# Per-tile queries, reordered rounds and six slots for gathered rows in a one-layer hybrid block

## The chip, the cores and the metric

The kernel runs on one core of a Trainium2 chip. Its engines are TensorE (PE; its weight loads are listed apart as PEld), VectorE (DVE), ScalarE (ACT), GpSimd (POOL, here the issuer of gathers) and SyncE (SP, here the issuer of all other DMAs). The metric is the device time of one execution in microseconds. Everything is fp32.

## The reference

One layer on 512 latent tokens of width 1024, with 256 context tokens ahead of them:

```python
pl = modulate(rmsnorm(h, norm_mix_g), m[:, 0], m[:, 1]) @ w_in
# column groups: A convolution, B chunked MLP, C bidirectional SSD, D bidirectional RWKV-7
h = h + m[:, 2] * (jnp.concatenate([y_a, y_b, y_c, y_d], -1) @ w_out)
f = modulate(rmsnorm(h, norm_ffn_g), m[:, 3], m[:, 4])
h = h + m[:, 5] * peer_ffn(f, wq, k1, k2, u_tab, v_tab)

def block(fb):                       # 128 tokens; 8 heads, 128 keys a side, top 16
    q = (fb @ wq).reshape(128, 8, 2, 128)
    s1 = einsum('thd,kd->thk', q[:, :, 0], k1); s2 = einsum('thd,kd->thk', q[:, :, 1], k2)
    v1, i1 = top_k(s1, 16); v2, i2 = top_k(s2, 16)
    top, pos = top_k(v1[..., :, None] + v2[..., None, :], 16)      # of 256
    idx = i1 * 128 + i2 at pos;  gate = softmax(top)
    act = gelu(einsum('thkd,td->thk', u_tab[idx], fb)) * gate
    return einsum('thk,thkd->td', act, v_tab[idx])
```

`u_tab` and `v_tab` have 16384 rows of 1024 numbers. The output is a final RMSNorm of h.

## The kernel before, in words

The program is written out by hand as one queue of instructions for each engine; semaphores (`sem`, and `bank_full`/`bank_free` for the eight banks of PSUM, taken by `take` and awaited by `full`) tie them together. Each engine runs its queue strictly in the order of the code, so the order in the text is the order of the work.

*Group D.* The tokens are cut into chunks of 128. For the two scan directions d and chunks q = 0 to 5 the loop `for q in range(NTILE + 1)` builds a triangular inverse by levels (`chunk_products`, `level_first`, `level_second`, `corner_first`, `corner_second` on TensorE, with masks on VectorE that raise `inv{d}` and copies on ScalarE that raise `invR{d}`), while the chunk before, r = q - 1, goes through `state_reads` (product Z, copied by ScalarE at L1263), `solved` (SA) and `chunk_results`.

*Scores.* The products of wq with the keys are formed first, `wp{hh}{q}`: 16 blocks of wq, already transposed, come through a ring of three (`wqr`), and ScalarE copies the result to `Wp` (L1309). A tile of 128 tokens then has its scores by `scores(i, n)`: 4 blocks of 512 columns, each 8 products over the width. The output projection `mixed_out(i)` and the transposes of f stand between them.

*Experts.* Tiles 0 and 1 fetch the rows that they need: the loop over p on VectorE and on GpSimd gathers one row for each of 128 tokens at a time (0.52 MB) from `peer_u` (`dot_product`, L2022) and, `LAG` = 24 positions later, from `peer_v` (`accumulate`, L2036), through `ROWS_IN` slots. Tiles 2 and 3 are dense: TensorE runs all of `peer_ut` past them, two tiles of the table for each m (`expert_dots(m)`, 64 of them, copied out with the GELU at L1345), then all of `peer_v` (`expert_sum(i)`, 128 of them). Table tiles come through a ring of three (`ring`). The dense gates are blended by TensorE from two one-hot factors in 128 blocks of four tokens: VectorE makes the first (L1979, L2013) and multiplies the blend into the gates (L1988), ScalarE makes the second by `distances` (L1353) and `one_hot_e2` (L1359). `route(i)` is the selection of the top 16 on VectorE, some 150 operations a tile; its softmax exponential is ScalarE's `softmax_exp` (L1334), for which VectorE waits (`exp_ready`, L1957).

What sets the order around the change is a handful of numbers: `route_ops(p)` (route operations in position p), `GATES_FROM` (the position in which the gates begin; one block a position after that), and `EXPS_AT`, `DOTS_AT`, `GATE_DOTS_AT` (behind which of its copies ScalarE makes an exponential or a GELU of row dots). SP's queue holds the loads in the order of the text.

## Time and profile before

| | |
|---|---|
| time, median of 3 runs | 2157.28 us (2153.08 to 2159.46) |
| time of the profiled execution | 2155.07 us |
| its span, first to last instruction | 2153.3 us |
| busy: PE, PEld, DVE, ACT, POOL | 1879.2, 1261.0, 1377.0, 535.5, 619.4 us |
| TensorE's mean granted clock | 0.927 |
| DMA | 477.59 MB, mean 222 GB/s |
| gathers, peer_u and peer_v | 256 and 256, 7.9 and 7.8 us from issue to landing |
| tables, peer_ut and peer_v | 128 and 128 loads of 512 KB |

Busy time is an average over stages: the page's slices of 54 us show DMA at 1 to 2 tenths for most of the first half and at 8 or 9 from 1070 us on, while TensorE is at 9 nearly everywhere. An fp32 product of the program appears as two matmul instructions. Releasers in brackets name what ended an engine's idle time; an engine's queue (DVEq, ACTq) is named when a semaphore was raised from it.

### The profile page before, as it was taken

How to read it: one execution, taken by the hardware profiler on the slowest of the kernel's cores; microseconds unless marked ns; L12 is line 12 of the kernel's file. 1: busy time of each engine (PE TensorE's matmuls, PEld its weight loads, DVE VectorE, ACT ScalarE, POOL GpSimd, SP SyncE). 2: the span in 40 equal slices, each digit the busy share in tenths (PEclk: the TensorE clock that was granted, in tenths of full speed). 3: DMA queues.
4: the chain of work that ended last, by engine and by line, in shares of the span. 5: the costliest groups of instructions: out<-in, count | busy, mean ns of one | idle time of the engine just before them, and what ended most of it. 6: DMA issues, size and time to landing. Idle time of an engine off the chain costs nothing.

```text
span 2153.3 us, 27972 instructions
## 1 busy us (share of the span) xinstructions
PE 1879.2 (87%) x10564; PEld 1261.0 (59%) x10564; DVE 1377.0 (64%) x2785; ACT 535.5 (25%) x1195; POOL 619.4 (29%) x518
## 2 busy tenths in 40 slices
PE   5799989956888878989998959999999899979991
PEld 2367656215777775434886848999955455434440
DVE  1370844664444422476999998887868778756667
ACT  1300321423222232011101124555444444100000
POOL 0000000000000000002254556566645565545453
PEclk8898999977898979999999979999999999989996
DMA  9121101521000025014898979999999899999995
GB/s 391 32 69 40 40 30 35 200 79 51 2 2 2 2 92 192 10 35 151 267 364 312 403 290 349 380 374 360 375 346 358 322 348 364 377 409 400 399 400 218
DMA packets 126837, 477.59 MB, mean 222 GB/s; under 512 B 14304, under 2 KB 15200, under 8 KB 123632
## 3 DMA queue, kind: packets, MB, share of 16 engines
q0 software_dynamic: 73728, 268.47, 32.8%
q1 hardware_dynamic: 52976, 207.34, 26.3%
q8 instruction: 84, 1.38, 0.3%
q14 instruction: 49, 0.40, 0.1%
HBM read 469.45 MB, written 6.31 MB: 221 GB/s over the span
## 4 chain that ended last, share of the span: by engine, by line
PE 49%; DVE 23%; DMA 17%; issue 5%; ACT 5%; POOL 2%; SPq 1%; DVEq 0%; ACTq 0%; POOLq 0%
PE psum L365 48%; DMA arena<-in_peer_u,idxG 8%; DMA arena<-in_peer_v,idxG 6%; DVE arena L2022 3%; DVE arena L2036 3%; POOL arena L1427 2%; DVE arena L1555 1%; DVE arena L1755 1%; DMA arena<-in_pos 1%; ACT arena L1077 1%; DVE arena L1756 1%; DVE arena L1954 1%; DVE arena L1951 1%; PE psum L368 1%; DMA arena<-in_wqT 1%
## 5 line engine op out<-in xcount | busy, mean ns | idle before, releaser
L365 PE MATMUL psum<-arena 64*64 64x64 f32 (+7 forms) x10346 | 1849.3, 356 | 208.2 <-DVEq L1449 49.2
L365 PEld LDWEIGHTS psum<-arena 128*128 128x128 f32 (+2 forms) x10346 | 1233.7, 181 | 817.4 <-issue 535.9
L1427 POOL DMA_INDIRECT arena<-in_peer_u,idxG x256 | 334.7, 1308 | 1349.3 <-DVEq L1449 981.4
L2036 DVE SCALAR_TENSOR_TENSOR arena<-arena 128x1024 f32<-128x1024 f32 x254 | 325.0, 1280 | 69.1 <-DMA arena<-in_peer_v,idxG 63.5
L2022 DVE CUSTOM_DVE_ANT_0 arena<-arena 128x1024 f32<-128x1024 f32 x256 | 312.8, 1222 | 85.8 <-DMA arena<-in_peer_u,idxG 84.6
L1427 POOL DMA_INDIRECT arena<-in_peer_v,idxG x256 | 284.2, 1110 | 156.4 <-DVE arena L2022 97.5
L1353 ACT ACTIVATE arena<-iota,arena 128x128 f32<-128x128 f32 x512 | 163.2, 390 | 8.4 <-DVEq L1449 5.4
L1359 ACT ACTIVATE arena<-arena 128x512 f32<-128x512 f32 x128 | 91.4, 714 | 132.1 <-PE psum L365 132.1
L1988 DVE TENSOR_TENSOR arena<-arena,psum 128x256 f32<-128x256 f32 x128 | 53.4, 417 | 71.6 <-PE psum L365 71.3
L1345 ACT ACTIVATE arena<-psum 128x512 f32<-128x512 f32 x64 | 37.0, 596 | 209.8 <-PE psum L365 209.7
L1340 ACT ACTIVATE arena<-arena 128x16 f32<-128x16 f32 x16 | 3.4, 213 | 336.4 <-DVE arena L2022 336.4
L1755 DVE COPY_PREDICATED arena<-levels,psum 128x256 f32<-128x256 uint8 x60 | 26.7, 444 | 73.3 <-PE psum L365 71.5
L1271 ACT ACTIVATE arena<-psum 128x256 f32<-128x256 f32 x60 | 23.0, 384 | 136.0 <-PE psum L365 136.0
L1979 DVE TENSOR_TENSOR arena<-iota,arena 128x256 f32<-128x256 f32 x128 | 53.7, 420 | 0.0
L2013 DVE TENSOR_TENSOR arena<-arena 128x256 f32<-128x256 f32 x128 | 53.5, 418 | 0.1
L368 PE MATMUL psum<-arena 128*128 128x128 f32 x218 | 32.7, 304 | 20.4 <-DVEq L1449 12.2
L368 PEld LDWEIGHTS psum<-arena 128*128 128x128 f32 x218 | 27.5, 155 | 28.7 <-DVEq L1449 15.5
L1743 DVE TENSOR_TENSOR arena<-psum,arena 128x128 f32<-128x128 f32 x24 | 7.0, 292 | 55.0 <-PE psum L365 51.5
L1538 DVE TENSOR_TENSOR arena<-psum,arena 128x48 f32<-128x48 f32 x1 | 0.2, 207 | 64.6 <-PE psum L365 64.6
L1533 DVE SCALAR_TENSOR_TENSOR arena<-arena 128x512 f32<-128x512 f32 x60 | 39.8, 742 | 0.0
L1328 ACT ACTIVATE arena<-psum 128x512 f32<-128x512 f32 x16 | 9.6, 597 | 107.0 <-PE psum L365 107.0
L1555 DVE SCALAR_TENSOR_TENSOR arena<-arena 128x256 f32<-128x256 f32 (+1 forms) x48 | 27.5, 615 | 0.8
(213 smaller groups left out, 811.3 us busy)
## 6 DMA issues: line engine op xcount, KB each, us to landing
arena<-in_peer_ut SPq DMA_DIRECT2D x128, 512.0 KB, 6.5
arena<-in_peer_v SPq DMA_DIRECT2D x128, 512.0 KB, 6.8
arena<-in_ada_w SPq DMA_DIRECT2D x16, 1024.0 KB, 5.1
arena<-in_w_in SPq DMA_DIRECT2D x25, 512.0 KB, 3.5
arena<-in_ada_w SPq DMA_DIRECT2D x4, 2048.0 KB, 13.2
arena<-in_wqT SPq DMA_DIRECT2D x16, 512.0 KB, 4.3
h_scratch<-arena SPq DMA_DIRECT2D x8, 512.0 KB, 5.8
arena<-in_peer_u,idxG POOLq DMA_INDIRECT x256, 7.9
```

Of the source, the lines that this page charges most:

```text
L365: return pe.matmul(o, l, r, start=start, stop=stop, **k)
L368: return pe.transpose(o, i, mat(IDENT))
L1353: a.do(act(away[n % 2][:, c, :], iota128[:, :], ACT.Abs, scale=-1.0, bias=idxT[a_tile][:, 1, t + c:t + c + 1]))
L1359: act(O2[n % 2].rearrange("p t j -> p (t j)"), away[n % 2].rearrange("p t j -> p (t j)"), ACT.Relu, scale=-1.0, bias=one_c).then_inc(sem(" ...
L1427: e.indirect_dma_start(rows_in[row % ROWS_IN], None, table, bass.IndirectOffsetOnAxis(ap=idxG[:, tile, c:c + 1], axis=0))\
L1555: v.do(stt(dst, src, w, dst, ALU.mult, ALU.add))
L1755: v.do(e.copy_predicated(q4(Xc[d]), mask_rows(1 - d, lv, 4), bank(b)[:, 0:256].rearrange("p (n c) -> p n c", c=Q)))
L1979: v.do(tt(x, bc(iota128[:, lo:lo + HALF].unsqueeze(1), shape), bc(idxT[a][:, 0, c:c + BLK_T].unsqueeze(2), shape), ALU.is_equal))
L1988: tt(x, x, bank(b)[:, 0:BLK_T * HALF].rearrange("p (t j) -> p j t", t=BLK_T), ALU.mult)\
L2013: weigh(*operands).then_inc(sem("o1_ready"), 1)
L2022: e.tensor_tensor_reduce(x, x, f_tok[p // P], 1.0, 0.0, ALU.mult, ALU.add, dots[:, p // 16 % 3, p % 16:p % 16 + 1]).then_inc(sem("row_used ...
L2036: stt(acc, x, w, acc, ALU.mult, ALU.add).then_inc(sem("row_used"), 1)
```

## The change

- Group D: `state_reads` of chunk q moves from the head of the next round to this round's end, between `corner_first` and `corner_second`, and ScalarE's copy Z moves with it; `chunk_results` of direction 0 now stands ahead of `level_first` of direction 1.
- Scores: the products `wp` are gone. Each tile forms its queries (`queries(i, n)`, four blocks of 32 products of 128x128x128, copied by ScalarE to `qT`) and multiplies them by the keys (`scores(i, n)`, 4 products a block). wq comes untransposed in 16 loads, eight when the rounds are over, eight behind the load of h.
- Gathered rows have six slots, the first factors a ring of two (it was four), the second factors a ring of three in which the distances are rectified in place (there were two rings of two, and the distances of block n + 1 were made ahead of block n's rectification).
- The numbers: gates from 62 instead of 66; from p = 42 four route operations a position, where there were six to p = 55 and then five; the exponential of route 1 behind dense pair 37 instead of 27, and the row GELUs some two to five steps later.

```diff
-ROWS_IN = 5
+ROWS_IN = 6
...
-O1_RING = 4
+O1_RING = 2
+O2_RING = 3
...
-GATES_FROM = 66
+QUERY_ORDER = (0, 1, 2, 3)
+GATES_FROM = 62
...
-EXPS_AT = {0: 2, 10: 3, 27: 1}
-DOTS_AT = {1: 0, 8: 1, 18: 2, 28: 3, 37: 4, 44: 5, 52: 6, 59: 7}
-GATE_DOTS_AT = {6: 8, 22: 9, 38: 10, 54: 11}
+EXPS_AT = {0: 2, 10: 3, 37: 1}
+DOTS_AT = {1: 0, 8: 1, 18: 2, 28: 3, 39: 4, 46: 5, 54: 6, 61: 7}
+GATE_DOTS_AT = {11: 8, 27: 9, 43: 10, 59: 11}
...
             for q in range(NTILE + 1):
                 r, building = q - 1, q < NTILE
-                for d in range(2):
-                    if r >= 0:
-                        state_reads(r, d)
...
                     for d in range(2):
                         corner_first(q, d)
                     for d in range(2):
+                        state_reads(q, d)
+                    for d in range(2):
                         corner_second(q, d)
...
-            pe.wait_ge(sem("keys"), 32)
-            for hh in range(16):
-                w_loads = len(range(hh % 3, len(COL_TILES), 4))
-                pe.wait_ge(sem(f"w_slot{hh % 3}"), 16 * (w_loads + hh // 3 + 1))
-                for q in range(2):
-                    b = take(pe, f"wp{hh}{q}", 2 + (2 * hh + q) % 4)
...
+            def queries(i, n):
+                b = take(pe, f"q{i}{n}", n + (0 if i == 2 else 4))
+                if i == 0:
+                    pe.wait_ge(sem(f"wq{n // 2}"), 16 * 8)
+                for hh in range(4 * n, 4 * n + 4):
+                    for k in range(KT):
+                        rows_of = fTg[i][:, k, :] if i < 2 else fT[:, k, (i - 2) * P:(i - 1) * P]
+                        last = mm(bank(b)[:, hh % 4 * P:(hh % 4 + 1) * P], wq[:, hh, k, :], rows_of, k == 0, k == KT - 1)
+                give(last, b)
...
             def scores(i, n):
+                pe.wait_ge(sem("q_ready"), 4 * QUERY_ORDER.index(i) + n + 1)
                 b = take(pe, f"s{i}{n}", n + (0 if i == 2 else 4))
-                for k in range(KT):
-                    rows_of = fTg[i][:, k, :] if i < 2 else fT[:, k, (i - 2) * P:(i - 1) * P]
-                    last = mm(bank(b), rows_of, Wp[:, k, n * 512:(n + 1) * 512], k == 0, k == KT - 1)
+                for hh in range(4 * n, 4 * n + 4):
+                    last = mm(bank(b)[:, hh % 4 * P:(hh % 4 + 1) * P], qT[i][:, hh, :], keysT[:, hh % 2, :])
                 give(last, b)
...
             sp.wait_ge(sem("d_rounds"), 1)
-            for hh in range(16):
-                if hh >= 3:
-                    b, k = use_of[f"wp{hh - 3}1"]
-                    sp.wait_ge(bank_full[b], k)
-                ld(wqr[hh % 3], A["wqT"][hh], f"w_slot{hh % 3}")
+            for hh in range(8):
+                ld(wq[:, hh, :, :], A["wq"][hh], f"wq{hh // 8}")
             sp.wait_ge(sem("y_done"), 4)
...
             def distances(n):
                 a_tile, t = divmod(n % NBLK * BLK_T, P)
-                if n >= 2:
-                    e.wait_ge(sem("o2_ready"), n - 1)
+                if n >= O2_RING:
+                    full(e, f"blend{n - O2_RING}")
...
             def second_factor(n):
-                if n + 1 < 2 * NBLK:
-                    distances(n + 1)
-                    a.all_but(BLK_T)
-                else:
-                    a.sync()
+                distances(n)
+                a.sync()
                 one_hot_e2(n)
...
             def route_ops(p):
-                return 8 if p < LAG else 6 if p < 56 else 5
+                return 8 if p < LAG else 6 if p < 42 else 4
```

Three places show the moved instructions. The first is TensorE at the end of a round, before; `invR` rows are `corner_second`, `d_KAR` rows the state reads:

```order
L365 MATMUL psum<-arena 64x64 [waits bank_free1,invR0]
L365 MATMUL psum<-arena 64x64 x3
L365 MATMUL psum<-arena 64x64 [waits bank_free3,invR1]
L365 MATMUL psum<-arena 64x64 x3
L365 MATMUL psum<-arena 128x128 [waits d_state0,d_vt,d_KAR0,bank_free6]
L365 MATMUL psum<-arena 128x64 x2
```

and now:

```order
L367 MATMUL psum<-arena 128x128 [waits d_state1,d_vt,d_KAR1,bank_free7]
L367 MATMUL psum<-arena 128x64 x2
L367 MATMUL psum<-arena 128x128
L367 MATMUL psum<-arena 128x64 x2
L367 MATMUL psum<-arena 64x64 [waits bank_free1,invR0]
L367 MATMUL psum<-arena 64x64 x3
```

The reads of both directions have passed ahead of `corner_second`; what follows `corner_second` is now the next chunk's first product.

The second is TensorE behind the last transposes of group D, before (the `wp` products, then `mixed_out(0)`; 32 blocks of `wp` in all):

```order
L368 MATMUL psum<-arena 128x128 x3
L365 MATMUL psum<-arena 128x128 [waits bank_free2,w_slot0,keys]
L365 MATMUL psum<-arena 128x128 x3
L365 MATMUL psum<-arena 128x128 [waits bank_free3]
L365 MATMUL psum<-arena 128x128 x3
L365 MATMUL psum<-arena 128x128 [waits bank_free4,w_slot1]
```

and now, from the same transposes:

```order
L370 MATMUL psum<-arena 128x128 x3
L367 MATMUL psum<-arena 128x512 [waits keys,bank_free0,y_done,w_out]
L367 MATMUL psum<-arena 128x512 x7
L367 MATMUL psum<-arena 128x512 [waits bank_free1]
L367 MATMUL psum<-arena 128x512 x7
```

`mixed_out` has moved up to the transposes. Behind it, where a tile had four score blocks of 8 products of 512 columns, it has four query blocks of 32 products of 128 columns and four score blocks of 4.

The third is ScalarE around the first exponential, before (L1328 copies scores):

```order
L1328 ACTIVATE arena<-psum 128x512 [waits act_done,bank_full0,h2_saved]
L1328 ACTIVATE arena<-psum 128x512 [waits act_done,bank_full1]
L1334 ACT_TABLE_LOAD [waits act_done]
L1334 ACTIVATE arena<-arena 128x128 [waits top_ready]
L1328 ACTIVATE arena<-psum 128x512 [waits act_done,bank_full2]
```

and now (L1333 copies queries, L1327 scores, L1347 is the exponential):

```order
L1333 ACTIVATE arena<-psum 128x512 [waits act_done,bank_full0,h2_saved]
L1333 ACTIVATE arena<-psum 128x512 [waits act_done,bank_full1]
L1333 ACTIVATE arena<-psum 128x512 [waits act_done,bank_full2]
L1333 ACTIVATE arena<-psum 128x512 [waits act_done,bank_full3]
L1327 ACTIVATE arena<-psum 128x512 [waits act_done,bank_full0]
L1327 ACTIVATE arena<-psum 128x512 [waits act_done,bank_full1]
L1347 ACT_TABLE_LOAD [waits act_done]
L1347 ACTIVATE arena<-arena 128x128 [waits top_ready]
```

The exponential keeps its place behind the second score block of tile 2, and four copies of queries now stand ahead of it.

## Rows read from the trace of the kernel before

**Rows 1.** The page's chain that ended last, share by engine.
```profile
PE 49%; DVE 23%; DMA 17%; issue 5%; ACT 5%; POOL 2%; SPq 1%; DVEq 0%; ACTq 0%; POOLq 0%
```

**Rows 2.** The timeline, 655 to 712: start us, us, engine, line, [idle before <-releaser].
```profile
658.23 0.67 PE L365 MATMUL psum<-arena 64*64 64x64 f32 x8 [1.70 <-ACTq L1045]
...
659.67 11.68 PE L365 MATMUL psum<-arena 64*64 64x64 f32 x144 [0.77 <-ACTq L1045]
...
666.13 0.39 ACT L1263 ACTIVATE arena<-psum 128x256 f32<-128x256 f32 x1 [2.17 <-PE psum L365]
...
672.52 11.41 PE L365 MATMUL psum<-arena 64*64 64x64 f32 x152 [1.17 <-DVEq L1449]
...
707.94 4.39 PE L365 MATMUL psum<-arena 64*64 64x64 f32 x22 [0.42 <-ACTq L1045]
```

**Rows 3.** The timeline, 765 to 880, the key products and w_out.
```profile
773.66 44.38 SPq L922 DMA_DIRECT2D arena<-in_wqT  x16
...
792.07 1.22 DVE L1835 TENSOR_TENSOR arena<-arena 128x1024 f32<-128x1024 f32 x1
...
809.90 7.78 PE L365 MATMUL psum<-arena 128*128 128x128 f32 x64 [0.66 <-DMA arena<-in_wqT]
...
814.00 0.60 ACT L1309 ACTIVATE arena<-psum 128x512 f32<-128x512 f32 x1 [0.30 <-PE psum L365]
...
818.09 0.91 SPq L922 DMA_DIRECT2D arena<-in_w_out  x2
...
827.44 27.73 PE L365 MATMUL psum<-arena 128*128 128x512 f32 x64 [1.84 <-DMA arena<-in_w_out]
```

**Rows 4.** The timelines of TensorE and VectorE, 855 to 1110 and 925 to 990.
```profile
929.52 30.60 PE L365 MATMUL psum<-arena 128*128 128x512 f32 x64 [8.83 <-ACTq L1045]
...
980.55 0.28 DVE L1957 TENSOR_REDUCE arena<-arena 128x8 f32<-128x128 f32 x1 [23.54 <-ACTq L1045]
```

**Rows 5.** The timelines of ScalarE and TensorE, 860 to 1290.
```profile
1268.51 0.31 ACT L1334 ACTIVATE arena<-arena 128x128 f32<-128x128 f32 x1 [38.05 <-DVEq L1449]
...
1286.87 1.97 PE L365 MATMUL psum<-arena 128*128 128x64 f32 x8 [21.75 <-DVE arena L2013]
```

**Rows 6.** Windows: busy us of PE, PEld, DVE, ACT, POOL; clock, DMA, GB/s.
```profile
1165.00:1230.00 65.00, 63.89 (x294) 55.03 (x293) 62.35 (x189) 6.67 (x12) 38.80 (x31) 1.00 0.99 385
...
1850.00:2107.00 257.00, 238.93 (x552) 101.16 (x551) 160.83 (x192) 2.44 (x6) 132.22 (x125) 0.97 1.02 401
2107.00:2130.00 23.00, 0.90 (x3) 0.07 (x1) 18.03 (x15) 0.00 (x0) 14.82 (x12) 0.63 0.81 286
```

**Rows 7.** Lines L1979 and L1345: ns min/median/max, first and last start.
```profile
L1979 DVE TENSOR_TENSOR arena<-iota,arena x128: 412/420/456, 1285.9 to 1845.5; 128x256 f32<-128x256 f32 x128
...
L1345 ACT ACTIVATE arena<-psum x64: 572/597/641, 1026.2 to 1566.9; 128x512 f32<-128x512 f32 x64
```

**Rows 8.** Waits of 1567 to 1850, then of 1850 to 2108: us, times, longest.
```profile
ACT arena L1359 <- PE psum L365: 107.5, 48, 3.6
...
POOL arena L1427 <- DVE arena L2036: 65.0, 54, 1.9
...
PEld psum L365 <- DMA arena<-in_peer_v: 51.5, 57, 15.7
```

**Rows 9.** Groups by form (busy us, mean ns), then L2036 until 1285.9.
```profile
L365 PEld LDWEIGHTS psum<-arena 128*128 128x128 f32 x6394 | 1080.1, 200 | 659.0 <-issue 455.9 <-DMA arena<-in_peer_v 51.5 <-DVE arena L2013 26.9
...
L2036 DVE SCALAR_TENSOR_TENSOR arena<-arena 128x1024 f32<-128x1024 f32 x254 | 325.0, 1280 | 69.1 <-DMA arena<-in_peer_v,idxG 63.5 <-issue 2.6 <-DVE arena L2029 0.5
L2022 DVE CUSTOM_DVE_ANT_0 arena<-arena 128x1024 f32<-128x1024 f32 x256 | 312.8, 1222 | 85.8 <-DMA arena<-in_peer_u,idxG 84.6 <-DVE arena L2048 0.2
...
L1951 DVE TENSOR_TENSOR arena<-arena 128x1024 f32<-128x1024 f32 x16 | 19.6, 1224 | 0.4
...
L1882 DVE FIND_INDEX8 i<-v,arena 128x8 uint32<-128x128 f32 x64 | 17.1, 285 | 0.0
...
L2036 DVE SCALAR_TENSOR_TENSOR arena<-arena x42: 1262/1268/1285, 1086.3 to 1277.4; 128x1024 f32<-128x1024 f32 x42
```

More of the change, by code:

```diff
@@ L104 @@
 NROW = 532
[L106 removed]
+IDENT, LT, LE, GT, GE, TRI, EYE, ONES, BLK = range(9)
 NMAT = 9
@@ L838, in _ @@
             pe.wait_ge(sem("fT_ready"), 2)
-            for n in range(4):
-                scores(0, n)
+            all_scores(0)
             mixed_out(2)
@@ L1287, in _ @@
                 for d in range(2):
+                    b = full(e, f"Z{q}{d}")
+                    a.step(act(Zs[d], bank(b)[:, 0:256], ACT.Copy))
+                    free(b)
+                    signal(f"d_Z{d}")
+                for d in range(2):
                     b = full(e, f"C{q}{d}")
@@ L1372, in _ @@
             transposed_rows(0)
-            for n in range(4):
-                scores(0, n)
+            all_scores(0)
             ffn_std(2)
@@ L1377, in _ @@
             transposed_rows(1)
-            for n in range(4):
-                scores(1, n)
+            all_scores(1)
             for i in (2, 3):
```

98 lines of the change are left out of this document (48 added, 50 removed).

## The prediction

> **What bounds the kernel now.** I read five views in this order: the page with its chain, the chain in order of time, the timelines of single stretches, the windows, and the waits. The chain reaches the end by turns of TensorE (49%), VectorE (23%) and DMA (17%) [rows 1]: no one engine is the bound, so each stage has to be read alone. In order of time there are five.
>
> (1) Until 773 us TensorE and VectorE hand the rounds of group D to one another. At a round's end TensorE waits 1.70 and 0.77 us for ScalarE around the two `corner_second`, then runs the state reads ahead of the next chunk's products, and later waits 1.17 us for the second direction's `inv`; the next round comes 48.3 us on (659.67, 707.94) [rows 2]. (2) From 773.66 to 827.44 stand the key products `wp` and the wait for w_out: SP sends `in_wqT` for 44.38 us and only then w_out [rows 3]. (3) Then TensorE forms the scores. VectorE ends route 0 early, but waits 23.54 us, to 980.55, for the softmax exponential, which ScalarE runs only behind the second score block of tile 2 [rows 4]; the first gathered row is therefore issued at about 982. (4) Dense dots beside routes: VectorE is 96% busy and DMA 99% at 385 GB/s in 1165 to 1230, and at 1286.87 TensorE has stood 21.75 us for its first gate block [rows 5, 6]. From 1285.9 to 1845.5 there is one gate block for each position p of the gather loop, so p cannot run ahead of TensorE [rows 7]. (5) In 1850 to 2107 DMA is 1.02 busy at 401 GB/s and TensorE waits for the v table; after it rows alone come, and some 20 us of sums follow the last [rows 6, 8].
>
> **1. Rounds.** No product is added or taken away. The state reads now fill the two waits, 1.70 + 0.77 = 2.47 us a round. The second read's copy comes 2.17 + 0.39 = 2.56 us after the first's [rows 2], so the pair is longer (some 5 us) than the waits, and `corner_second` comes later by the rest; `solved` needs that only after the chunk products, so it stays hidden. `chunk_results` of direction 0 now stands ahead of the second `level_first`: 1.17 us. Five rounds x 3.64 = 18, and 1 or so for the last: **-19 us**. As bounds I take 5 (ScalarE's queue has the Z copies ahead of C and of `fresh`, for which VectorE may then wait) and 26 (the reads hidden whole in later rounds).
>
> **2. The key products go.** `y_done` falls at 793.3 (last product at 792.07 plus 1.22); w_out is issued at 818.09 and TensorE starts 9.35 us later [rows 3]. Without the ring of wqT SP stands at `y_done` in time: eight `wq` loads, 4.2 MB, take some 13 us at 320 GB/s or more and are issued 20 us ahead. Start: 793.3 + 0.5 + 9.35 = 803.1 instead of 827.4, **-24 us**. The h load is still issued behind w_out, with the same distance to VectorE; the other half of wq (4.2 MB) lies behind it and is wanted by the third query block, some 50 us later.
>
> **3. Queries for each tile.** Before, a tile took 64 instructions of 512 columns, 27.7 us [rows 3]. Each fp32 product is two instructions, so a tile now has 256 + 32 of 128 columns. The key products had the same shape: 64 in 7.78 us, 0.122 each; the ScalarE copy of each 8 follows the one before after 0.30 + 0.60 us, 0.112 each [rows 3]. I take 0.117: 33.7 us and 0.5 for the hand-over, +6.5 a tile. Up to the exponential: two tiles, 13, and of the third 256 + 16 instructions (31.8) in place of 32 (13.8), 18; route 0 starts 22 us later against the transposed rows, so `residual(3)` and the gap of 8.83 us [rows 4] grow by some 2. In all **+33** to the first gather and +28 to the first dense dot: gathers start 19 + 24 - 33 = **10 us earlier**, dots 15.
>
> **4. The gates start earlier.** p is 24 plus the accumulations so far, one of which is a plain product: 43 before 1285.9, p = 67 [rows 9]; p = 42 was at 1168. Until there VectorE has the same work, so 1158. Then it has 4 route operations a p, not 6 (5 from p = 56). That helps little: of 385 GB/s TensorE's two tiles of 0.52 MB per 6.9 us take 152, and some 250 are left for two rows a p (1.05 MB), 4.1 us: 21 p, 86 us, p = 63 at 1244. The first block stood at p = 67 and now stands at 63, 1245 instead of 1286: **-41 us**. TensorE has its 33rd pair of dots at about 1004 + 33 x 6.9 (32 instructions of half of rows 3's 0.433) + 9 for a wait on ScalarE that stays = 1241, just then, and ScalarE no longer stops at pair 27 for 38.05 us [rows 5]; that exponential has gone to pair 37. What is late next is VectorE. In 17 positions it has 17 x 2.58 (1.22 + 1.28 and 0.08 to read the sum), 16 blocks x 1.26, 50 light route operations x 0.21 to 0.29 and 12 x 1.22 [rows 7, 9]: 90 to 94 us, where TensorE wants 70 (64 blocks in the 280 us to 1566.9 [rows 7], 4.37 each). **+20**, bounds 5 and 45. The sums begin 21 us earlier.
>
> **5. Ring of three, factor in place.** ScalarE's block is four distances and a rectification in a row, some 2 us of 4.4; in 1567 to 1850 it waited 107.5 us for TensorE [rows 8]. The first factor's comparison now waits for the blend for which the product behind it waited anyway: 0.42 us later on VectorE, with 6.8 us of dots on TensorE meanwhile. Both at 0; if that cover goes, up to 0.42 x 128 = 54 us. ScalarE's stops for row dots come one p earlier against the blocks: -3. The gates end 24 us earlier.
>
> **6. The last stretch.** Blocks begin 4 positions earlier, so at their end 8 more rows are left: 4.2 MB at 401 GB/s, +10.5. Six row slots to the table ring's three give the gathers a larger share of a full DMA and TensorE a smaller one; the total is what it is. Once TensorE was done, rows alone came at 286 GB/s for 23 us [rows 6], of which about 7 go. Bounds: 0 from the slots, or all that the first rival gives.
>
> Sum: -24 + 10.5 - 7 = -21 from the profiled execution's 2155.1 (span 2153.3 and 1.8 around it): 2134. The median of the three runs lies 2.2 higher: **2136 us**.
>
> DMA is at 401 GB/s where it is full [rows 6]. The Trainium skill, "DMA: Bandwidth & Descriptors", section "Measured (HBM→SBUF, 128 partitions, SWDGE, issued from GpSimd)", has 425 for one transfer of 16 MB; by it the last 110 MB would take 259 us and not 274, an estimate that no row here reaches.
>
> **Rivals.** *Slots were the bound (faster).* In 1850 to 2107 GpSimd issued 125 rows, one each 2.06 us, so five slots go round in 10.3. If that round holds with six, a row comes each 1.71 us, and the last 146 rows take 250 us, not 283: 2103. For it: GpSimd waits 65.0 us there for accumulations to free a slot. Against: DMA 1.02 busy, and TensorE waiting 51.5 us for the same DMA [rows 6, 8].
>
> *The gain is lost at VectorE (no change).* If the 17 positions that hold both routes and gates cost 110 us and not 92, or the shorter ring of first factors shows at 0.15 us a block: 2155. For it: VectorE was 96% busy at 1165. Against: what it must do there adds up to 94 at most.
>
> *Queries are bound by weight loads (slower).* The 848 query and score instructions ahead of the first gather each carry a new 128x128 weight, and loads of that shape have a mean of 200 ns [rows 9]. At 0.20 each they cost 170 us for the 99 taken, +70: 2206. It decides from 0.142 us an instruction, (21 + 99) / 848. Against: the key products, with the same loads, at 0.112 to 0.122 [rows 3].
>
> The Trainium skill, "TensorE: Matmul & The Clock Gate", section "LDWEIGHTS (loading the stationary operand)", gives 107 ns for 128 columns, and its section "The mechanism" hides a load only behind a product in other rows of the array; with a pass of some 53 ns that is an estimate of 0.160, +36 us, 2172. By that rule the trace disagrees: its 0.122 is below.
>
> **How the numbers follow.** Forecast 0.55, with a range of its own from the bounds of steps 1, 3, 4 and 6 of 2118 to 2152; slots 0.22 (2090 to 2118); no change 0.12 (2150 to 2164); slower 0.11, of which 0.04 near 2172. Low and high, 2097 and 2161, leave out the far part of the slots and the slow case. A measurement tells 0.3%, 6.5 us, from no change. Slots and nearly all of the forecast are faster than that, 0.76; same 0.12, slower 0.12.
>
> **What would show it.** Step 1: TensorE's wait of 1.70 us gone and a round of 44.6 us. Step 2: w_out issued right behind `y_done`, near 775. Step 3: a tile's queries and scores in 34 us, the first gather near 972. Step 4: the first block near 1245, TensorE then waiting for VectorE until about 1335, and no ScalarE wait at pair 27. Step 6: DMA full to the end and TensorE ending after 2085. It would be wrong with queries at over 0.14 us an instruction, with TensorE idle before the first block as now, or with rows at under 2 us each while DMA stays at 400.

## The result, and the profile after

The changed kernel takes 2097.19 us (median of 4, 2086.53 to 2102.43), the kernel before, measured beside it, 2158.37 (2153.08 to 2161.47): a ratio of 0.9713 with a 95% interval of 0.9669 to 0.9756, 61 us faster where 21 were forecast. The profiled execution of the changed kernel is its fastest: 2086.53 us, span 2084.7.

Stage by stage, from profiled execution to profiled execution:

| | before | after | difference | forecast |
|---|---|---|---|---|
| rounds end (first load of wq issued) | 773.66 | 733.68 | -40.0 | -19 |
| from there to the first dense copy | 252.5 | 246.2 | -6.3 | +4 |
| first to last dense copy | 540.7 | 531.3 | -9.4 | -6 |
| from there to the last gate block | 278.6 | 263.1 | -15.5 | -3 |
| from there to the end of the span | 307.8 | 310.4 | +2.6 | +3.5 |

The five differences add up to the 68.6 us between the spans. The rounds, the stretch behind them and the sums with gates are 10 us or more from the forecast. The page's chain of the changed kernel stands against [rows 1]:

```profile
PE 54%; DVE 21%; DMA 13%; ACT 6%; issue 4%; POOL 2%; SPq 1%; DVEq 0%; ACTq 0%; POOLq 0%
```

TensorE's share of the chain has grown by 5 points, and those of DMA and VectorE have shrunk by 4 and 2. The timeline of TensorE through a round of the changed kernel, against [rows 2]:

```profile
603.68 0.95 PE L367 MATMUL psum<-arena 64*64 64x64 f32 x40 [1.05 <-ACTq L1043]
605.09 13.39 PE L367 MATMUL psum<-arena 64*64 64x64 f32 x224 [0.46 <-ACTq L1043]
618.81 3.76 PE L367 MATMUL psum<-arena 64*64 64x64 f32 x88 [0.33 <-DVEq L1451]
...
638.39 4.78 PE L367 MATMUL psum<-arena 64*64 64x64 f32 x56
644.22 0.94 PE L367 MATMUL psum<-arena 64*64 64x64 f32 x40 [1.05 <-ACTq L1043]
645.63 4.54 PE L367 MATMUL psum<-arena 64*64 64x64 f32 x80 [0.46 <-ACTq L1043]
```

The waits of 1.70 and 1.17 us are gone, 1.05 and 0.46 are left, and the next round comes after 40.54 us (605.09 to 645.63). The waits that could go are 3.64 us; this round is 7.7 shorter, the four others, from transpose to transpose, 4.8 to 5.5. What is missing stands in the windows (busy us of PE, PEld, DVE, ACT, POOL; then granted clock, DMA share, GB/s), in the third number from the right. Before, behind the waits of [rows 2]:

```profile
656.00:659.00 3.00, 1.21 (x21) 0.94 (x17) 0.62 (x2) 2.53 (x6) 0.00 (x0) 0.97 0.00 0
659.00:662.00 3.00, 2.33 (x14) 2.21 (x15) 0.00 (x0) 2.30 (x8) 0.00 (x0) 0.50 0.02 5
662.00:665.00 3.00, 3.00 (x16) 3.00 (x16) 0.00 (x0) 0.77 (x3) 0.00 (x0) 0.50 0.00 0
665.00:669.00 4.00, 4.00 (x89) 3.76 (x88) 1.11 (x5) 0.39 (x1) 0.00 (x0) 0.50 0.01 4
669.00:672.00 3.00, 2.35 (x31) 2.14 (x30) 2.31 (x10) 1.15 (x3) 0.00 (x0) 0.99 0.01 3
672.00:675.00 3.00, 2.48 (x22) 2.36 (x23) 0.41 (x1) 0.39 (x1) 0.00 (x0) 0.58 0.00 0
```

and after, in the same place of a round:

```profile
605.00:610.00 5.00, 4.91 (x86) 4.74 (x86) 3.57 (x14) 1.88 (x5) 0.00 (x0) 1.00 0.01 3
610.00:620.00 10.00, 9.57 (x163) 8.98 (x163) 2.66 (x8) 1.15 (x3) 0.00 (x0) 1.00 0.01 2
...
640.00:646.00 6.00, 4.49 (x97) 4.21 (x98) 0.70 (x3) 4.68 (x14) 0.00 (x0) 1.00 0.00 0
```

0.50 is TensorE's lower level of 1.2 GHz, 1.00 the upper one of 2.4. Before, it ran the ten microseconds behind the wait of 0.77 us at the lower level, and part of those behind the wait of 1.17; after, none in this round. The Trainium skill, "TensorE: Matmul & The Clock Gate", section "HAM oscillation — how this bites in real kernels", describes a kernel whose engine falls back to the half clock at every recurring gap. The rows above agree in kind, with 0.50 behind the gaps, but not in size: there each gap is a wait for DMA of some 3 to 5 us, and here 1.70 and 0.77 us were followed by the fall.

The largest single piece lies behind the last round, where only the reads and results of the last chunk are left. The first window is from before, behind the waits of 1.70 and 0.77 us; the second is from after, where the reads have moved ahead:

```profile
753.00:774.00 21.00, 19.05 (x96) 18.61 (x96) 1.12 (x3) 3.54 (x10) 0.00 (x0) 0.53 0.00 1
```

```profile
720.00:734.00 14.00, 11.68 (x117) 11.13 (x115) 2.38 (x7) 5.90 (x14) 0.00 (x0) 1.00 0.01 2
```

From the last transposes of the rounds to their end it took 24.1 us before and 14.2 after, a quarter of the 40. Over the five rounds and this piece TensorE has the same 3676 instructions, before and after:

```profile
526.62:773.66 247.04, 212.50 (x3676) 193.94 (x3672) 96.85 (x262) 61.85 (x154) 0.00 (x0) 0.86 0.01 2
```

```profile
525.20:733.68 208.48, 186.54 (x3676) 168.78 (x3672) 96.93 (x262) 61.87 (x154) 0.00 (x0) 0.98 0.01 3
```

So 26.0 of the 38.6 us between them are the same instructions run faster, at a mean granted clock of 0.98 instead of 0.86, and 12.6 are waits that went.

The key products, w_out, and a tile's queries, against [rows 3] and [rows 4]: SP's queue and TensorE, then VectorE and GpSimd.

```profile
733.68 3.98 SPq L924 DMA_DIRECT2D arena<-in_wq  x8
753.60 0.80 SPq L924 DMA_DIRECT2D arena<-in_w_out  x2
...
759.65 29.66 PE L367 MATMUL psum<-arena 128*128 128x512 f32 x64 [9.69 <-DMA arena<-in_w_out]
...
868.26 34.56 PE L367 MATMUL psum<-arena 128*128 128x128 f32 x288 [8.83 <-ACTq L1046]
...
941.52 0.29 DVE L1959 TENSOR_REDUCE arena<-arena 128x8 f32<-128x128 f32 x1 [45.76 <-ACTq L1046]
...
943.57 1.08 POOL L1429 DMA_INDIRECT arena<-in_peer_u,idxG  x1 [942.40 <-DVEq L1451]
```

VectorE's wait of 45.76 us is for the softmax exponential of route 0, twice the 23.54 of [rows 4].

The gates and the dense copies by line (ns min/median/max, first and last start), against [rows 7]:

```profile
L1981 DVE TENSOR_TENSOR arena<-iota,arena x128: 375/425/496, 1212.7 to 1774.3; 128x256 f32<-128x256 f32 x128
...
L1358 ACT ACTIVATE arena<-psum x64: 579/597/641, 979.9 to 1511.2; 128x512 f32<-128x512 f32 x64
```

The timelines of TensorE and ScalarE in the sums with gates:

```profile
1512.02 187.18 PE L367 MATMUL psum<-arena 128*128 128x512 f32 x696 [0.89 <-ACT arena L1358]
...
1563.30 0.22 ACT L1353 ACTIVATE arena<-arena 128x16 f32<-128x16 f32 x1 [10.08 <-DVE arena L2024]
1629.09 0.21 ACT L1353 ACTIVATE arena<-arena 128x16 f32<-128x16 f32 x1 [10.09 <-DVE arena L2024]
```

ScalarE still stops for row dots, four times, but TensorE works through these two without a gap and has one of 0.42 us behind the third. In the kernel before each of its four stops was followed by one:

```profile
1601.81 0.21 ACT L1340 ACTIVATE arena<-arena 128x16 f32<-128x16 f32 x1 [11.39 <-DVE arena L2022]
...
1603.90 67.70 PE L365 MATMUL psum<-arena 128*128 128x64 f32 x248 [2.16 <-issue]
...
1677.00 72.33 PE L365 MATMUL psum<-arena 128*128 128x64 f32 x256 [5.39 <-issue]
```

The windows behind the longest of these gaps, in the kernel before:

```profile
1676.00:1680.00 4.00, 3.00 (x10) 2.51 (x11) 1.02 (x3) 3.94 (x11) 0.08 (x1) 0.50 0.95 387
1680.00:1684.00 4.00, 4.00 (x7) 1.58 (x7) 2.41 (x4) 2.02 (x6) 2.49 (x2) 0.64 0.14 27
```

The clock is at 0.50 there, and the DMA falls to 27 GB/s right behind it. The other three gaps were milder: behind the one that ends at 1603.90 the clock was 0.57 (1604 to 1608), behind the last two it stayed at 1.00, and in the 4 us behind each of the three DMA had 352 GB/s or more. The last stretch after, against [rows 6]:

```profile
1790.00:2020.00 230.00, 210.75 (x471) 87.51 (x472) 147.38 (x180) 0.65 (x3) 121.59 (x114) 0.96 1.02 408
2020.00:2045.00 25.00, 18.27 (x42) 7.19 (x40) 18.87 (x18) 1.79 (x3) 14.37 (x14) 0.97 1.01 391
2045.00:2062.00 17.00, 0.00 (x0) 0.00 (x0) 14.50 (x12) 0.00 (x0) 8.72 (x8) 0.50 0.82 303
```

### The profile page after: what moved, and what is told of

The parts are those of the page before. It is cut to its first block, busy times and chain, and to the rows that moved or that the text cites. A ratio compares the mean times of both kernels' runs of the same rounds, so it can differ in the third digit from the quotient of the medians.

```text
span 2084.7 us, 29114 instructions
## 1 busy us (share of the span) xinstructions
PE 1837.9 (88%) x11204; PEld 1283.5 (62%) x11204; DVE 1372.0 (66%) x2785; ACT 529.7 (25%) x1179; POOL 642.9 (31%) x518
## 4 chain that ended last, share of the span: by engine, by line
PE 54%; DVE 21%; DMA 13%; ACT 6%; issue 4%; POOL 2%; SPq 1%; DVEq 0%; ACTq 0%; POOLq 0%
PE psum L367 53%; DMA arena<-in_peer_v,idxG 5%; DMA arena<-in_peer_u,idxG 5%; DVE arena L2024 3%; DVE arena L2038 2%; DMA arena<-in_peer_ut 2%; POOL arena L1429 2%; DVE arena L1557 1%; DVE arena L1757 1%; DMA arena<-in_pos 1%; ACT arena L1078 1%; DVE arena L1758 1%; DVE i L1896 1%; SPq L924 1%; DVE i L1884 1%
## 5 line engine op out<-in xcount | busy, mean ns | idle before, releaser
L367 PE MATMUL psum<-arena 64*64 64x64 f32 (+7 forms) x10986 | 1809.8, 339 | 181.3 <-DVEq L1451 42.4
L367 PEld LDWEIGHTS psum<-arena 128*128 128x128 f32 (+3 forms) x10986 | 1258.9, 176 | 726.3 <-issue 474.4
L1429 POOL DMA_INDIRECT arena<-in_peer_u,idxG x256 | 295.7, 1155 | 1110.9 <-DVEq L1451 942.4
L1429 POOL DMA_INDIRECT arena<-in_peer_v,idxG x256 | 346.6, 1354 | 301.4 <-DVE arena L2038 254.0
L370 PE MATMUL psum<-arena 128*128 128x128 f32 x218 | 30.6, 287 | 19.1 <-DVEq L1451 12.2
L370 PEld LDWEIGHTS psum<-arena 128*128 128x128 f32 x218 | 24.9, 145 | 27.6 <-DVEq L1451 15.5
L1333 ACT ACTIVATE arena<-psum 128x512 f32<-128x512 f32 x16 | 9.6, 597 | 112.5 <-PE psum L367 112.5
L1880 DVE MAX8 v<-arena 128x8 f32<-128x128 f32 x64 | 14.2, 281 | 33.3 <-ACTq L1046 32.5
## 6 DMA issues: line engine op xcount, KB each, us to landing
arena<-in_ada_w SPq DMA_DIRECT2D x4, 2048.0 KB, 14.1
```

What stands on the lines that cost most here:

```text
L367: return pe.matmul(o, l, r, start=start, stop=stop, **k)
L370: return pe.transpose(o, i, mat(IDENT))
L1429: e.indirect_dma_start(rows_in[row % ROWS_IN], None, table, bass.IndirectOffsetOnAxis(ap=idxG[:, tile, c:c + 1], axis=0))\
```

## The experiments

Two theories stood at the start. *Clock*: the rounds gained twice what their waits held because the waits pulled TensorE's clock down. *Waits only*: they gained what the waits held, and the rest belongs to another part of the change. For the sums: *position* (where ScalarE's stop for row dots stands) against *ring* (how many second factors are finished).

### The rounds

**The new order of the rounds alone, in the kernel before.**

```diff
-                for d in range(2):
-                    if r >= 0:
-                        state_reads(r, d)
...
                         corner_first(q, d)
+                    for d in range(2):
+                        state_reads(q, d)
...
-                if building:
-                    for d in range(2):
+                for d in range(2):
+                    if building:
                         level_first(q, d, 1)
-                for d in range(2):
                     if r >= 0:
                         chunk_results(r, d)
```

> The kernel before with the whole new order of the rounds and nothing else of the change. Theory clock: the two short waits of 1.70 + 0.77 us at a round's end let TensorE's granted clock fall to 0.50, and filling them keeps it at 1.00, so the rounds end as early as in the changed kernel, about 38 us sooner: 2157 becomes 2115 to 2125, the granted clock is 1.00 throughout a round, and a round takes 40.5 us. Theory waits only: what is gained is the idle time that the reads fill, 3.6 us a round, so 18 to 20 us: 2138, a round of 44.6 us; the rest of the 40 us seen would come from another part of the change. Either way what follows the rounds moves unchanged, since the end follows them one to one.

Measured: 2125.87 us (2119.96 to 2132.17), ratio 0.9857 (0.9833 to 0.9880); from median to median 31.5 us less. The rounds end at 739.19 and have the same 13.39 us row as the changed kernel. "Waits only" with its 2138 is out. The clock is not at 1.00 all the time, though: in the round at 571.54 the 184 instructions for which the changed kernel took 9.04 us took 13.48.

**Only the reads and their copies moved.**

```diff
                         corner_first(q, d)
+                    for d in range(2):
+                        state_reads(q, d)
                     for d in range(2):
                         corner_second(q, d)
```

> The kernel before with only state_reads and the Z copies moved to the round's end; chunk_results keeps its place, so the third wait, 1.17 us for inv of direction 1, stays or grows. Theory clock: the fall to 0.50 at the round's end (659 to 669) goes, the one behind the 1.17 us wait (0.58 and 0.85 in 672 to 678) stays: 28 to 32 us sooner, 2125 to 2130. Theory waits only: 2.47 us a round, 12 to 14 us sooner, 2144.

Measured: 2126.21 us (2120.16 to 2137.37), ratio 0.9839 (0.9806 to 0.9873), within the 2125 to 2130 of the clock theory: as far as the intervals tell, all of the rounds' gain is in this half.

**Only `chunk_results` ahead of the second `level_first`.**

> The kernel before with only chunk_results of direction 0 put ahead of level_first of direction 1. Theory clock: the 1.17 us wait goes and with it the fall behind it (about 2 us at a half clock a round), but the waits at the round's end and their fall to 0.50 stay: 8 to 16 us sooner, 2141 to 2149. Theory waits only: 1.17 us in each of five rounds, 6 us sooner, 2151.

Measured: 2147.26 us (2146.39 to 2152.62), ratio 0.9966 (0.9947 to 0.9986): 10 us less by the medians and 7 by the ratio. Four executions lie at 2146 to 2147 and three at 2152 to 2153, so this run does not decide between 2151 and 2141 to 2149. The waits of 1.70 and 0.77 are all there, the 1.17 is gone; the two halves alone add up to more than the whole.

**Dead work in the wait.** The sharpest test: nothing is moved, twelve products are added that nobody reads.

```diff
+                    take(pe, f"fill{q}", 6, 0)
+                    for _ in range(FILLER):
+                        last = mm(bank(6)[:, 0:Q], AR[0][:, 0, ORDER[0][q], 0, :], Bt[0][:, 0, 0:Q])
+                    give(last, 6)
                     for d in range(2):
                         corner_second(q, d)
```

> The kernel before in its old order, with twelve more products of 64 columns (24 instructions, some 1.5 to 2.5 us) that nobody reads between corner_first and corner_second of each round, where TensorE waits 1.70 us. Work is added and none is moved. Theory clock: without the 1.70 us of idling the clock stays at 1.00 through the 9 us behind it, which saves some 4.5 us a round against at most 0.8 us of delay: 15 to 25 us faster than before, 2132 to 2142, clock 1.00 there. Theory waits only: added work cannot help: no change to 5 us slower, 2157 to 2162.

Measured: 2139.25 us (2135.47 to 2145.12), ratio 0.9915 (0.9888 to 0.9942): 18 us faster with more work. TensorE's timeline of this kernel in one round:

```profile
653.54 11.76 PE L366 MATMUL psum<-arena 64*64 64x64 f32 x192
666.93 11.50 PE L366 MATMUL psum<-arena 64*64 64x64 f32 x152 [1.63 <-DVEq L1454]
```

and its windows:

```profile
653.00:660.00 7.00, 7.00 (x78) 6.63 (x76) 1.35 (x4) 5.15 (x13) 0.00 (x0) 1.00 0.01 2
660.00:667.00 7.00, 5.24 (x125) 4.83 (x125) 3.83 (x14) 2.58 (x7) 0.00 (x0) 1.00 0.02 4
667.00:672.00 5.00, 5.00 (x41) 4.93 (x42) 0.00 (x0) 0.38 (x1) 0.00 (x0) 0.66 0.00 0
```

The first wait is filled and the clock behind it is 1.00; behind the wait that was left, 1.63 us, it is 0.66. This round takes 44.8 us (608.74 to 653.54), that of [rows 2] 48.3. That is the largest gain of a round, and the other four gained 1.0 to 2.0 us. More than half of the 16.1 us by which the rounds end earlier, 8.6, lies behind the last round, in the piece that ran at 0.53 in the kernel before:

```profile
742.00:758.00 16.00, 14.94 (x150) 14.37 (x144) 2.85 (x8) 5.90 (x14) 0.00 (x0) 1.00 0.01 2
```

Work was added and the engine finished earlier, with the granted clock at 1.00 where it had been at 0.50 and 0.53; "waits only", which had 2157 to 2162, falls.

**The changed kernel with the old rounds.** The edit of the first experiment in reverse.

> The changed kernel with the rounds put back into their old order, all else as changed. Theory clock, parts independent: the rounds cost back what they saved alone, about 32 us: 2097 becomes 2125 to 2132. Rival, the rounds' gain is partly counted twice (something later gives it only together with the other parts, or hides it): 19 us or less, up to 2116, or over 40.

Measured: 2131.95 us (2128.71 to 2135.73), 34.8 above the changed kernel by the medians and 41 by the ratios to before (0.9902 and 0.9713, with intervals of some 7 and 9 us to either side): the rounds are worth 32 us alone and 35 to 41 with the rest, so they hardly depend on it.

**Dead work in the changed kernel's rounds.** Programs with the same new rounds had them end between 733.7 and 751.2 us, and the changed kernel's own executions lie 16 us apart. The reason is to be seen in a round of a run told of below, with a one-position edit far behind the rounds, in the timeline of TensorE and in the windows:

```profile
607.63 18.11 PE L367 MATMUL psum<-arena 64*64 64x64 f32 x224 [0.46 <-ACTq L1043]
```

```profile
607.00:612.00 5.00, 4.54 (x61) 4.31 (x57) 3.84 (x14) 1.49 (x4) 0.00 (x0) 0.59 0.02 3
612.00:617.00 5.00, 5.00 (x35) 4.76 (x35) 0.00 (x0) 0.77 (x2) 0.00 (x0) 0.50 0.00 0
```

The same 224 instructions take 18.11 us here and 13.39 elsewhere: the waits that are left, 1.05 and 0.46, still let the clock fall in some rounds. Seven dead products stand between `corner_first` and `state_reads`:

```diff
+FILLER = 7
...
+                    take(pe, f"fill{q}", 6, 0)
+                    for _ in range(FILLER):
+                        last = mm(bank(6)[:, 0:Q], AR[0][:, 0, ORDER[0][q], 0, :], Bt[0][:, 0, 0:Q])
+                    give(last, 6)
                     for d in range(2):
                         state_reads(q, d)
```

> The changed kernel with seven dead products of 64 columns (14 instructions, about 0.7 us) between corner_first and state_reads of each round, where the 1.05 us wait for ScalarE then shrinks to some 0.4. Theory clock: the fall that some rounds of some executions still show (18.1 instead of 13.4 us for the same 224 instructions) goes; the median comes to the fastest executions of the changed kernel, 2085 to 2092, with a narrow spread. Rival, the waits left are too short to matter and the added work shows: 2097 to 2102.

Measured: 2091.40 us, and four executions within 4.8 us (2089.12 to 2093.89) in place of 15.9. Its timeline of TensorE:

```profile
607.60 0.94 PE L368 MATMUL psum<-arena 64*64 64x64 f32 x40 [0.32 <-ACTq L1048]
609.01 13.39 PE L368 MATMUL psum<-arena 64*64 64x64 f32 x224 [0.47 <-ACTq L1048]
```

Each of its three full rounds has the 13.39. A shorter fall is left, 0.84 in 711 to 722, and the rounds end at 740.25, not ahead of the changed kernel's fastest. The spread is smaller as expected, over four executions each; that the time is lower is not shown, as the ratios to before, 0.9680 (0.9646 to 0.9713) and 0.9713 (0.9669 to 0.9756), overlap.

### Queries, slots and numbers

**Queries per tile alone, in the kernel before** (old rounds, five slots, old rings and numbers).

> The kernel before with the products wp replaced by queries for each tile (and wq loaded untransposed), with the old rounds, slots, rings and numbers. By the traces of before and after, w_out is issued 24 to 28 us sooner and the queries take 29 us back up to the first exponential: first gather where it was, first dense dot some 6 us sooner. Theory null: 2150 to 2158. Rival, the queries are a gain of their own, since fewer table tiles then wait or the rows meet fewer dots: 2140 or less. My own sum had +9 to the gathers.

Measured: 2157.33 us (2151.89 to 2165.17), ratio 1.0022 (1.0001 to 1.0042). w_out is issued at 791.90 instead of 818.09, and the exponential stands at 977.9 instead of 978.9. The exchange of the key products for queries is worth nothing at the end: the first gate block, which hangs on the rows, stands at 1282.3 against 1285.9.

**Five slots in the changed kernel.**

```diff
-ROWS_IN = 6
+ROWS_IN = 5
```

> The changed kernel with five slots for gathered rows instead of six. Theory DMA bound (the prediction's): the last stretch has the same bytes at the same rate, so at most the 7 us of step 6 come back: 2097 to 2104. Rival slots: rows come one each 2.06 us instead of 1.71, with 114 rows in the last stretch: 25 us or more slower, 2122 or over.

Measured: 2107.60 us (2101.73 to 2118.19), ratio to before 0.9763 (0.9739 to 0.9787), 10 us above the changed kernel, with intervals that overlap. From the last gate block to the end it takes 318.7 us, the changed kernel 310.4; its dense stage is longer too, 538.9 against 531.3, which neither theory had. Neither theory's number: somewhat more than 7, far from 25.

**Five slots and the old rings.**

```diff
-        O2 = [at(188 + 2 * i, BLK_T, P) for i in range(O2_RING)]
+        O2 = [at(188 + 2 * i, BLK_T, P) for i in range(2)]
+        O1 = [at(192 + i, BLK_T, HALF) for i in range(O1_RING)]
+        away = [at(196 + 2 * i, BLK_T, P) for i in range(2)]
```

> The changed kernel with five slots and, beside that, the old rings of the gates' factors (two distances, two second factors, four first factors). Against the run with five slots alone it is the worth of the new rings. Theory ring: the gaps of 2 to 5 us behind ScalarE's four stops return: 10 to 15 us slower than with five slots alone. Rival position: the stops lie late enough in the changed kernel, so within 3 us of the run with five slots alone.

Measured: 2107.25 us (2104.09 to 2107.81), ratio to before 0.9767 (0.9748 to 0.9785). Against five slots alone, 0.4 us: the new rings give nothing here but the room for the sixth slot. The sums with gates take 262.0 us with the old rings, 264.8 with the new ones and five slots, 263.1 in the changed kernel. The stretch behind them is 319.9 us, so with five slots two runs agree on 8 to 10 us there.

**All old numbers in the changed kernel.**

> The changed kernel with all of the old numbers: gates from 66, the old pace of the route, exponential at pair 27, row GELUs at the old places. Theory of the prediction, step 4: the first gate block comes 4 positions later, the last stretch has 8 rows less to fetch, and ScalarE stops again at pair 27 for over 30 us: 15 to 30 us slower, 2112 to 2127. Rival: the gates' start only moves work between VectorE and DMA, within 6 us: 2091 to 2103.

Measured: 2106.95 us (2099.61 to 2113.95), 9.8 above, which is between the two ranges. Three parts by the profile, each against the changed kernel: dense stage 541.7 us, +10.4; sums with gates 277.2, +14.1; last stretch 297.9, -12.5. The first gate block stands 259.2 us behind the first dense copy, before 259.7, after 232.8.

### The sums

**The row GELUs of the gate stage five positions later, in the kernel before.**

```diff
-GATE_DOTS_AT = {6: 8, 22: 9, 38: 10, 54: 11}
+GATE_DOTS_AT = {11: 8, 27: 9, 43: 10, 59: 11}
```

> The kernel before with GATE_DOTS_AT at {11, 27, 43, 59} alone: each of the four GELUs of row dots in the gate stage comes five positions of the row loop later. Theory position: ScalarE then finds the row dots finished, or nearly, instead of waiting 11.3 us four times, and TensorE loses neither the gaps of 2.16 to 5.39 us nor the clock behind them: 10 to 15 us faster, 2143 to 2148. Rival, ring: the stops come from VectorE's pace, the gaps from second factors that are too few: no change, 2157.

Measured: 2137.21 us (2136.24 to 2141.54), ratio 0.9917 (0.9885 to 0.9949), 18 us less by one line of numbers and more than either theory had. The sums with gates take 261.2 us, 17.4 less. ScalarE no longer waits for row dots there, and TensorE has no gap.

**One position later, in the kernel before** (`{7: 8, 23: 9, 39: 10, 55: 11}`).

> The kernel before with GATE_DOTS_AT {7, 23, 39, 55}: each of the four GELUs one position later than before, no more. Theory threshold: TensorE has some 10 us of finished factors and dots in hand when ScalarE stops; before, the stops last 11.2 to 11.6 us and just exceed it, one position (4.3 us) later they last about 7 and do not, so the four gaps and the clock behind them go as with five positions: 2137 to 2142. Rival gradual: one fifth of the 18 us, 2153.

Measured: 2140.53 us (2136.37 to 2143.15), ratio 0.9915 (0.9881 to 0.9948). One position gives what five give; the sums take 261.3 us. The stops and the stretch of TensorE that runs through them:

```profile
1567.79 282.69 PE L365 MATMUL psum<-arena 128*128 128x512 f32 x1036 [0.88 <-ACT arena L1345]
...
1601.42 0.22 ACT L1340 ACTIVATE arena<-arena 128x16 f32<-128x16 f32 x1 [6.67 <-DVE arena L2022]
1669.66 0.22 ACT L1340 ACTIVATE arena<-arena 128x16 f32<-128x16 f32 x1 [8.09 <-DVE arena L2022]
```

**One position earlier, in the changed kernel** (`{10: 8, 26: 9, 42: 10, 58: 11}`, the position of the row loop that the kernel before has).

> The changed kernel with each of those four GELUs one position earlier ({10, 26, 42, 58}). Theory position: the stop of ScalarE grows by about a position, 4 us, beyond what the ring of three holds, so TensorE gets gaps of 2 to 5 us again: 8 to 15 us slower, 2105 to 2112. Rival, ring: three finished second factors cover it, no change: 2095 to 2100.

Measured: 2120.57 us (2116.97 to 2123.18), 23.4 above, outside both ranges. The gaps are back:

```profile
1582.65 0.22 ACT L1353 ACTIVATE arena<-arena 128x16 f32<-128x16 f32 x1 [14.41 <-DVE arena L2024]
...
1584.89 66.03 PE L367 MATMUL psum<-arena 128*128 128x64 f32 x248 [2.25 <-issue]
```

The sums with gates take 278.3 us, as before (278.6). The two profiled executions are 33.7 us apart: 15.2 are that, and 16.4 are the rounds, which end at 750.11 by the falls of clock shown above; why all four executions of this kernel lie so high, with the same rounds as the changed kernel, is open.

So a stop below some length costs nothing, and a longer one costs a gap. Its length alone does not set the edge. With the old rings stops of 6.5 to 8.1 us left gaps under 0.7 us and stops of 9.8 to 12.2 left 1.8 to 5.5. With the new rings and six slots stops of 8.1 to 10.1 us left at most 0.5 and stops of 12.5 to 14.4 left 2.3 to 4.7; with five slots one of 12.72 left only 0.56. The longest gap often stands behind the shortest stop of a run: 3.98 us behind one of 9.78 in the run with only `chunk_results` moved, 4.73 behind one of 13.46 in this one; why is open. A stop of 10.09 us left 4.30 with the old rings (the kernel before with dead work) and nothing with the new, so the ring of three carries a longer stop, but ScalarE also comes to its stop 3 us earlier with it (14.41 against 11.39 in the same position). In the times the position decides, and the rings show nothing.

### A faster version

**The exponential of route 0 earlier, in the changed kernel.** VectorE waits 45.76 us for it (the row at 941.52 above), while ScalarE stands idle between the copies of queries.

```diff
                 for n in range(4):
                     queries(i, n)
+                    if (i, n) == (1, 3):
+                        softmax_exp(0)
                 for n in range(4):
                     scores(i, n)
-                    if (i, n) == (2, 1):
-                        softmax_exp(0)
```

> The changed kernel with the exponential of route 0 moved ahead: ScalarE runs it behind the queries of tile 1 instead of behind the second score block of tile 2. VectorE waited 45.8 us for exponentials in the changed kernel; the first gather comes 25 to 45 us sooner. Theory head start: GpSimd and VectorE run ahead by that time until the gates hold the row loop, fewer rows are left for the last stretch, and 10 to 30 us are gained: 2067 to 2087. Rival, the row loop is held by the gates (a block a position) and by TensorE, which this doesn't move: within 6 us, 2091 to 2103.

Measured: 2083.21 us (2078.90 to 2093.15), ratio to before 0.9671 (0.9637 to 0.9704), 14 us below the changed kernel by the medians and 9 by the ratios; the intervals overlap. The first gather is issued at 914.74, 28.8 earlier:

```profile
905.93 1.28 ACT L1347 ACT_TABLE_LOAD   x1 [0.17 <-ACT arena L1333]
907.22 0.31 ACT L1347 ACTIVATE arena<-arena 128x128 f32<-128x128 f32 x1
...
914.74 1.09 POOL L1429 DMA_INDIRECT arena<-in_peer_u,idxG  x1 [913.58 <-ACTq L1046]
```

The surer sign is in the stages: the dense one, which the noise of the rounds does not touch, takes 518.5 us against 531.3; the 13.02 us for which TensorE waited for ScalarE in the changed kernel at 1106.15 are 2.16 here.

**The same with the dead work in the rounds.**

> The same filler and the exponential of route 0 behind the queries of tile 1. Theory clock: what the filler gives the changed kernel comes off here too, 2070 to 2078 from 2083. Rival: 2083 to 2088.

Measured: 2082.68 us (2079.64 to 2087.70), ratio 0.9638 (0.9603 to 0.9672). By the medians it is 0.5 us from the run without the filler and by the ratios 7, with intervals that overlap, so what the filler gave above isn't shown to add. It is the fastest of all by its median, 3.6% below the kernel before.

**The same exponential, gates from 66.**

> The exponential of route 0 early as in the run of that name, and gates from 66 instead of 62, with the row GELUs of the gate stage at {7, 23, 39, 55}, the same positions of the row loop. Theory trade: the first gate block comes about 10 us later, the last stretch has 8 rows less (10 us at 401 GB/s), the sums keep 263 us: within 5 us of 2083. Rival head start: VectorE and the gathers are 34 us ahead and would otherwise wait, so the later start costs the dense stage less than it gives the last stretch: 2070 to 2078.

Measured: 2107.59 us (2101.85 to 2111.73), 24 us above the version with gates from 62 by the medians, 17 by the ratios. Its last stretch is 11.7 us shorter (298.1 against 309.8), near the 10 of the trade; its dense stage is 29 longer (547.8 against 518.5), as TensorE stands for the first block again and then, many times until past 1318, for VectorE. The first two of these waits:

```profile
1246.36 1.97 PE L367 MATMUL psum<-arena 128*128 128x64 f32 x8 [10.19 <-ACT arena L1371]
1250.54 21.07 PE L367 MATMUL psum<-arena 128*128 128x64 f32 x96 [2.21 <-DVE arena L2015]
```

Both theories missed: the gates' start is no even trade, and the head start of the rows does not pay for a later one. The two profiled executions are 30.4 us apart, and 12 of these are the rounds once more (751.16 against 739.36).

## Why the prediction was right and wrong

The direction was right and the size was not: 21 us forecast, 61 measured, from a likeliest case that reached down to 2118. The measured median stands 0.2 us inside the low end of the range, which was drawn there for the slots rival, and that isn't what happened: that the range holds it is luck.

- **Step 1, rounds: wrong, the step that failed.** It said -19, "five rounds x 3.64" and 1 for the last, and the clock was not in it. Measured were 40.0 in the profiled executions and 31.5 to 34.8 by the medians of two pairs of runs, beyond the bound of 26 that was drawn from waits. The waits themselves gave 12.6, less than 18, as 1.05 and 0.46 us of them stayed; 26.0 came from the same instructions at a higher clock, and the piece behind the last round alone gave 9.9 for the 1. A sign of it was in the trace of the kernel before: the run of 144 products took 11.68 us in [rows 2] and 10.57 in the round before it, a difference that no wait makes. The prediction also took the 48.3 us of one round for every round; the three with the same 728 instructions were 46.1, 48.3 and 46.7 (their transposes start at 608.48, 654.55, 702.81 and 749.52), unequal for the same work, the mark of a clock that changes.
- **Step 2, w_out: right.** Issued 19.9 us behind the rounds' end in place of 44.4, -24.5 for -24. TensorE followed it after 6.05 us and not 9.35, 3.3 us that the sum did not have.
- **Step 3, queries: the price of a piece right, the sum too high.** A tile took 34.56 us for 288 instructions, 0.120 each, where 0.117 was taken; weight loads did not bind. From the issue of w_out the first dense copy came 18.2 us later than before and not 28: 3.3 by the shorter lag just told. For the rest no run gives a full account; a tile before had gaps of its own, as the 30.60 us of [rows 4] for the work of 27.73 show, and the sum did not count them. To the first gather it was +28.8 from TensorE's start, for +33.
- **Step 4, gates: right.** The first block stands 26.9 us earlier against the first dense copy, 26 were worked out (41 - 15). The loss at VectorE, from the first block to the last dense copy, is 17.5 us (298.5 against 281.0), for 20; TensorE's last wait for it is the 7.14 us that end at 1287.28, nearer than the 1335 forecast. There is no stop at pair 27.
- **Step 5, sums: the rings right, the stops wrong.** Both rings at 0 is what the run with old rings shows. The stops "one p earlier against the blocks: -3" were mis-sized: the sums fell by 15.5 us, and two pairs of runs give 15.2 and 17.3 us in the sums for that one position, a third 17.4 for five. The prediction gave no working for its 3. What the runs show is close to a threshold: a stop that the finished factors cover costs nothing, and one that goes beyond costs the gap and, behind two of the four, a fall of the clock. Of the 17.3 us some 12 are idle time of TensorE (12.7 against 0.8 in the stretch).
- **Step 6, last stretch: right.** +2.6 for +3.5; DMA at 408 GB/s to 2020. The slots gave 8 us there for the 7.
- **Rivals.** Slots as the bound: no, five cost 10 us and not the 33 by which that rival was ahead of the forecast. Gain lost at VectorE: no, the 17.5 us are in the sum. Weight loads: no, 0.120 is below the 0.142 from which it decides. The estimate of 0.160, worked out from the Trainium skill, "TensorE: Matmul & The Clock Gate", sections "LDWEIGHTS (loading the stationary operand)" and "The mechanism", was too high as well.

The miss of the profiled execution, 47 us, is 21 from the rounds, 12.5 from the sums, 10 from steps 2 and 3, 3.4 from the dense stage and 1 from the last stretch. By the medians it is 39: the other three executions of the changed kernel are 9 to 16 us longer than the profiled one, at a mean granted clock of 0.934 to 0.938 against 0.943; where in them the clock fell was not recorded.

## What to carry to other kernels

Ahead of pricing a wait of TensorE, read the granted clock in narrow windows behind it: if it falls there, the wait costs itself and the extra time of what then runs at the half clock, and moving independent products into it can pay more than the wait; here even dead ones paid. Look at every recurrence, as the falls are not alike: here the largest was in the short piece behind the last round. A wait that an engine's stock of finished inputs covers is worth nothing until the stock runs out and then costs at once, so ask how far from that edge each recurring stop is before scaling a gain with its length. Rounds of the same instructions with unequal lengths in one profile are a finding by themselves; count the instructions first.

## What the runs showed of the hardware

- TensorE's granted clock fell to 0.50 behind waits of 1.70 and 0.77 us in a row of short products, and stayed there for some ten microseconds of work (659 to 669). A wait of 1.63 us was followed by the same 152 instructions in 9.87 us in one round of the kernel before and 11.50 in the kernel with the filler, and waits of 1.05 and 0.46 by 224 in 13.39 or 18.11: a wait of a given length does not settle it.
- The same 3676 instructions kept TensorE busy for 212.5 us at a mean granted clock of 0.86 and for 186.5 at 0.98.
- Twenty-four dead instructions in each round made a kernel 18 us faster (2139.25 against 2157.36).
- An fp32 product of 128 columns with a new weight each time took 0.120 us an instruction over 288 of them.
- With TensorE late by 5.39 us in the sums, DMA went from 387 to 27 GB/s within 4 us, and the 35 us from 1680 on had 296 GB/s against 369 in the changed kernel from 1512 to 1774. In the 4 us behind each of three shorter gaps it had 352 or more.
